# The u and v table blocks of a decoder layer, loaded in two halves by SyncE's and ScalarE's queues

## What was changed

From block 6 on, SyncE loads only partitions 0 to 63 of a block and ScalarE issues the load of partitions 64 to 127 in its own queue, at the end of its step n, for block n + 4, after a wait that both low halves of block n + 1 are made. That is the block whose slot is refilled. Blocks 2 to 5 are loaded by SyncE in two parts. The landing semaphore now counts 32 for a block. (TS is 64, P is 128, F_U is 120.)

```diff
--- before.py
+++ after.py
@@ -475,7 +475,7 @@
 
 
         def hi_block(act, b):
-            act.wait_ge(block_landed[b % 3], 16 * (b // 3 + (b % 3 == 2)))
+            act.wait_ge(block_landed[b % 3], 32 * (b // 3 + (b % 3 == 2)))
             nc.scalar.activation(whi[:, b % 2 * D:(b % 2 + 1) * D], slots[b % 3], ACT.Copy).then_inc(hi_done, 2)
 
         def lo_part(dve, b, parts):
@@ -487,9 +487,16 @@
             nc.vector.tensor_tensor(lows[b % 2][:, at], *(t[:, at] for t in halves), ALU.subtract).then_inc(lo_done, len(parts))
 
         B_LAST = B_U + B_V - 1
+        SHARED_FROM = 6
+
+        def load_rest(act, b):
+            if SHARED_FROM <= b <= B_LAST:
+                src = u_blocks[b] if b < B_U else v_blocks[b - B_U]
+                act.wait_ge(lo_done, 2 * F_U + 2 * (b - 3) + 2)
+                act.dma_start(slots[b % 3][TS:P, :], src[TS:P, :]).then_inc(block_landed[b % 3], 16)
 
         def last_hi_half(act, z):
-            act.wait_ge(block_landed[B_LAST % 3], 16 * (B_LAST // 3 + (B_LAST % 3 == 2)))
+            act.wait_ge(block_landed[B_LAST % 3], 32 * (B_LAST // 3 + (B_LAST % 3 == 2)))
             nc.scalar.activation(last_hi[:, z * HALF:(z + 1) * HALF], slots[B_LAST % 3][:, z * HALF:(z + 1) * HALF],
                                  ACT.Copy).then_inc(hi_done, 1)
 
@@ -526,7 +533,10 @@
                     load(i * 4 + (4 + s), s)
 
             def load_block(b):
-                sp.dma_start(slots[b % 3], u_blocks[b] if b < B_U else v_blocks[b - B_U]).then_inc(block_landed[b % 3], 16)
+                src = u_blocks[b] if b < B_U else v_blocks[b - B_U]
+                sp.dma_start(slots[b % 3][0:TS, :], src[0:TS, :]).then_inc(block_landed[b % 3], 16)
+                if b < SHARED_FROM:
+                    sp.dma_start(slots[b % 3][TS:P, :], src[TS:P, :]).then_inc(block_landed[b % 3], 16)
 
             def load_gates(p):
                 sp.dma_start(gate_in[p % 2], gates_at[:, 2 * p:2 * p + 2, :].rearrange("p c t -> p (c t)")
@@ -1276,6 +1286,7 @@
                 route_helps(n)
                 if n == B_U - 1:
                     gelus(n - 1)
+                load_rest(act, n + 4)
 
             weight_hi(1, 1)
 
@@ -1289,6 +1300,7 @@
                 if c == 0:
                     act.wait_ge(row_used, ROWS)
                     A(dots, dots, ACT.Gelu).then_inc(dots_act, 1)
+                load_rest(act, B_U + c + 4)
             act.wait_ge(row_used, 2 * ROWS)
             for j in range(2):
                 act.wait_ge(low_products, j + 1)
```

## The computation

```python
def peer(h, w_query, sub_keys, expert_u, expert_v):
    ...
    gate = jax.nn.softmax(best, axis=-1)
    ...
    def chunk(args):
        tc, ec, gc = args
        u_sel = expert_u[ec]
        a = jax.nn.gelu(jnp.einsum('cd,chkd->chk', tc, u_sel).astype(jnp.float32), approximate=False)
        w = (gc * a).astype(tc.dtype)
        return jnp.einsum('chk,chkd->cd', w, expert_v[ec])
```

## Baseline

| | value |
|---|---|
| median of 3 | 1956.75 us |
| profiled execution: its time, its span | 1958.53 us, 1956.5 us |
| TensorE busy, whole span | 1941.3 us (99%) |
| VectorE, ScalarE, GpSimd busy | 1664.2 us (85%), 1121.8 us (57%), 659.6 us (34%) |
| 850 to 1100 us: TensorE, VectorE, ScalarE busy of 250 us; DMA share | 249.67, 243.75, 153.82; 0.96 |
| SyncE's queue (q1) | 414.05 MB, 57.9% of 16 engines' span |
| GpSimd's queue (q0) | 149.49 MB, 22.9% |
| ScalarE's wait for blocks of u and v to land, 850 us to the end | 13.8 + 11.1 + 10.1 + 7.9 = 42.9 us |

### Profiler output for the unedited kernel

One profiled execution on the slowest core, in us unless ns is written; L12 is line 12 of the kernel. 1 busy time (PEld: TensorE's weight loads), 2 busy tenths in 40 slices (PEclk: granted clock), 3 DMA queues, 4 the chain that ended last, 5 costly groups with the idle time before them and its releaser, 6 DMA issues.

```text
span 1956.5 us, 32644 instructions
## 1 busy us (share of the span) xinstructions
PE 1941.3 (99%) x11722; PEld 1764.6 (90%) x11722; DVE 1664.2 (85%) x2523; ACT 1121.8 (57%) x1588; POOL 659.6 (34%) x409
## 2 busy tenths in 40 slices
PE   9999999999999999999999999999999999999998
PEld 8899989998989888999999999999888888888886
DVE  8777778777888777999999999988888988888887
ACT  7665556555677455666565666645555545554554
POOL 0201110011000001877777777675222221223220
PEclk9999999999999999999999999999999999999999
DMA  6745654566455556999999999999999999999997
GB/s 238 254 162 193 203 193 159 185 204 197 157 177 188 185 184 228 333 338 343 327 345 339 335 339 356 328 364 344 359 379 375 382 378 378 380 375 376 376 380 246
DMA packets 137575, 566.50 MB, mean 290 GB/s; under 512 B 44008, under 2 KB 52080, under 8 KB 88112
## 3 DMA queue, kind: packets, MB, share of 16 engines
q1 hardware_dynamic: 87296, 414.05, 57.9%
q0 software_dynamic: 49936, 149.49, 22.9%
q10 hardware_dynamic: 288, 2.36, 0.3%
HBM read 548.31 MB, written 16.88 MB: 289 GB/s over the span
## 4 chain that ended last, share of the span: by engine, by line
PE 90%; DVE 4%; DMA 3%; ACT 1%; issue 1%; SPq 0%; DVEq 0%; ACTq 0%
PE psum L925 27%; PE psum L617 15%; PE psum L902 15%; PE psum L907 10%; PE psum L621 8%; PE psum L603 3%; PE psum L602 3%; PE psum L607 3%; DMA arena<-u_cols 1%; DMA raw<-v_rows 1%; ACT whi L479 1%; DVE wlo L487 1%; DVE xr L487 1%; DVE arena L1813 1%; PE psum L797 1%
## 5 line engine op out<-in xcount | busy, mean ns | idle before, releaser
L473 DVE TENSOR_TENSOR wlo<-raw,whi 128x1024 fp32r<-128x1024 f32 x242 | 296.2, 1232 | 111.7 <-PE psum L621 74.5
L902 PE MATMUL psum<-xr,whi 128*128 128x384 f32 x2048 | 381.0, 337 | 2.2 <-ACT whi L479 2.2
L925 PE MATMUL psum<-whi,xr 128*128 128x512 f32 x1512 | 363.8, 389 | 1.5 <-DVE psum L1916 0.9
L902 PEld LDWEIGHTS psum<-xr,whi 128*128 128x128 f32 x2048 | 351.1, 188 | 3.0 <-ACT whi L479 2.7
L925 PEld LDWEIGHTS psum<-whi,xr 128*128 128x128 f32 x1512 | 283.4, 188 | 61.7 <-DVE psum L1916 1.3
L479 ACT ACTIVATE whi<-raw 128x2048 fp32r<-128x2048 f32 x168 | 321.0, 1911 | 25.0 <-DMA raw<-v_rows 13.8
L617 PE MATMUL psum<-xr,whi 128*128 128x512 f32 x1296 | 330.2, 397 | 0.4 <-issue 0.4
L466 ACT ACTIVATE whi<-raw 128x1024 fp32r<-128x1024 f32 x244 | 250.4, 1053 | 104.1 <-DMA raw<-stream 47.9
L1364 POOL DMA_INDIRECT arena<-v_rows,small x64 | 143.8, 2247 | 395.4 <-DVE arena L1825 391.9
L617 PEld LDWEIGHTS psum<-xr,whi 128*128 128x128 f32 x1296 | 232.4, 189 | 44.3 <-issue 0.8
L487 DVE TENSOR_TENSOR wlo<-raw,whi 128x1024 fp32r<-128x1024 f32 (+1 forms) x126 | 197.7, 1574 | 26.5 <-issue 21.8
(11 more groups left out here) (282 smaller groups left out, 3228.3 us busy)
## 6 DMA issues: line engine op xcount, KB each, us to landing
raw<-stream SPq DMA_DIRECT2D x244, 512.0 KB, 3.3
raw<-v_rows SPq DMA_DIRECT2D x85, 1024.0 KB
raw<-u_cols SPq DMA_DIRECT2D x84, 1024.0 KB
arena<-v_rows SPq DMA_DIRECT2D x43, 1024.0 KB
arena<-u_cols SPq DMA_DIRECT2D x42, 1024.0 KB
gates<-arena POOLq DMA_DIRECT2D x8, 1536.0 KB, 9.6
small<-gates SPq DMA_DIRECT2D x62, 192.0 KB
arena<-x_t SPq DMA_DIRECT2D x4, 544.0 KB, 6.8
```

Source lines behind the costliest of these rows:

```text
L473: nc.vector.tensor_tensor(wlo[:, k % 2 * HALF:(k % 2 + 1) * HALF], raw[:, s * HALF:(s + 1) * HALF], f(whi[:, s * HALF:(s + 1) * HALF]), AL ...
L902: mm(bank(at, 0, 2 * TD), hi_w[:, c * P:(c + 1) * P], z_all[:, :, c, 0:TD // TS, :], start=c == 0, stop=False)
L925: last = mm(at[:, (b * 4 + j * 2 + n) * 512:(b * 4 + j * 2 + n + 1) * 512], weights, src, start=begin, stop=end, skip_group_check=True)
```

## Measured

Change in run time: +28.0%.

The changed kernel takes 2498.09 us, the median of 4 runs (2495.3 to 2521.01), against 1954.8 us for the kernel before in the same number of runs. The ratio is 1.2801, with a 95% interval of 1.2757 to 1.2845. The profiled execution took 2496.94 us, with a span of 2494.9 us.

A forecast was written before the change was run, and what follows sets the result against it. TensorE was taken to bound the kernel from about 850 us on, with DMA nearly as full. 1956.75 - 2.7 = 1954 us at best, plus perhaps 1 us given back: 1955 us, 8 times in 10 between 1949 and 1966.

The forecast's parts named there:

- The bytes stay the same: Loads of table blocks: the bytes do not change, only who asks for the second 64 partitions, and when.
- TensorE bounds, the DMA engines are nearly as full, but just in time is enough: From about 850 us on: TensorE busy 247.22 of 250 us in u, DMA engines 0.98 full, tables arriving just in time.
- The capped gain of 2.7 us: TensorE's waits for late copies, 2.7 us in three places, are the most the change can save: 1954 us at best.
- a free lateness of 2.5 us: Copies are due about one block minus their own 1.91 us before TensorE wants them, so some 2.5 us late is free.
- the rest would cancel within 0.3%: Later second halves and a larger table share from a second hardware queue cancel within the slack; within 0.3%, chance 0.62.
- ScalarE reaches the new issue only after its copy, 1.1 to 1.7 us later: ScalarE is in its copy from 1000.99 to 1002.90 us, then issues, so the second half leaves 1.1 to 1.7 us later.
- The strongest way to the other side: ScalarE's waits delay its next issues; one block in six of 250 holds TensorE 0.5 us: about 1976 us; slower, chance 0.22.

The follow-up runs named there:

- experiments 2 and 3: Changed kernel, two queues, halves written to even and odd partitions: 2 reads the matching rows, 1960.83 us; 3 reads the first and last 64 rows, 1958.27 us.

## Review

### Why the prediction was wrong

The change had SyncE load partitions 0 to 63 of each 1 MB block of u and v and ScalarE partitions 64 to 127. The prediction was 1955 us, from 1949 to 1966; measured were 2498.09 us against 1954.8, a ratio of 1.2801 (1.2757 to 1.2845).

**The main cause.** The changed kernel is 28% slower because a transfer that writes 64 neighbouring partitions on one side of partition 64 moves at about 0.6 of the rate of one spread over all 128, and the DMA engines, at a share of 0.98, had no room for that. Between 900 and 1300 us SyncE's queue moved 91.15 MB in 59.8% of the 400 us of 16 DMA engines in the kernel before, which is 23.8 GB/s an engine; in the changed kernel it moved 32.61 MB in 35.2%, which is 14.5 GB/s. With both halves in SyncE's queue alone the kernel took 2505.96 us at 14.8 GB/s; with the two queues kept and even partitions given to one, odd ones to the other, it took 1960.83 us. With the halves written to even and odd partitions but read from the first and last 64 rows it took 1958.27 us, and with even and odd rows written to the first and last 64 partitions 2527.76 us. So it is the destination's partitions, not the queue, the issuer, the size, the time of issue or the place in HBM.

The two engine rates, for 512 KB on one side and 1 MB over all 128 partitions, stand at 14.5 / 23.8 = 0.61. That the place of the cut counts, experiments 5 and 6 show: with SyncE loading partitions 32 to 95 and ScalarE the rest, in two transfers of 32 partitions, the kernel took 2308.61 us, against 2493.34 us for transfers of the same sizes cut at 64 and 96. So not any 64 neighbours are slow, though SyncE's queue moved at 17.4 GB/s an engine there and not at 23.8. Running the two halves at once gains little: two queues took 2498.09 us and one queue 2505.96. Nor must one transfer span all 128 partitions: those of 64 even and 64 odd ones moved 349 GB/s in the u stretch against 350 before. What in the chip sets the two sides of partition 64 apart, and why the transfer across it stays below 23.8, no run shows.

**"The bytes stay the same", and so the sum.** The prediction held that the change alters only who asks for the second 64 partitions, and when, and so took a 512 KB half to be half the work of 1 MB. This step failed. The bytes were the same, 566.5 MB, but their rate was not: 350 GB/s became 238 among the blocks of u, 380 became 239 among those of v. No term of the sum had a rate in it, so none could show the loss.

**"TensorE bounds, the DMA engines are nearly as full, but just in time is enough".** As a reading of the kernel before it was right: TensorE busy 247.22 of 250 us, DMA share (the mean busy share of the 16 DMA engines) 0.98. What was not drawn from it is that with a share of 0.98 nothing is left for a lower rate. TensorE needed 4.64 us for a block of u; a third less rate must come out as time beyond that, and it did, at 6.49 us a block: the chain that sets the end went from 90% TensorE to 61% DMA.

**The capped gain of 2.7 us and a free lateness of 2.5 us.** The prediction let the kernel gain at most the 2.7 us that TensorE had waited for late copies, and took some 2.5 us of lateness to be free. Neither could be put to the test in the change itself. With even and odd partitions, where the rate was whole, the rest of the change (second queue, two transfers, issue by ScalarE) came to 1.0032 of the time before (1.0017 to 1.0047), about 6 us more. ScalarE's waits for blocks rose there from 42.9 us to 36.8 + 18.5 + 11.4 + 2.6 = 69.3 us and TensorE stayed at 247.65 busy of 250 us. TensorE's wait for late copies was 0.8 + 0.5 = 1.3 us there, against 2.7 + 0.7 = 3.4 us before, so the later copies did go into free time. Still the expected gain of 1 to 3 us was not there, and that the rest would cancel within 0.3% was close. Which part of it costs these 6 us was not tried, and the two profiled spans, 1957.3 and 1956.5 us, do not show it.

**"ScalarE reaches the new issue only after its copy, 1.1 to 1.7 us later".** Wrong in its mechanism: three issues of the changed kernel at about 1200 us start 0.02 to 0.06 us after the copy has begun (1199.63 after 1199.61 us). They do leave late, 0.72, 1.43 and 2.85 us after SyncE's half of the same block, but what holds them is the wait for a block to land that stands ahead of the copy, not the copy's 1.91 us. The delay had no part in the outcome that shows, since with SyncE as the only issuer of both halves the kernel took 2505.96 us, within 8 us of the change.

**The strongest way to the other side.** The prediction's way to a slower kernel was that ScalarE's waits for late blocks delay its next issues and lateness feeds on itself, with 1976 us. It was on the right side, with the wrong cause and a 26th of the size: 21 us over its 1955, against 543 measured.

**Where the 538 us of the two spans show.** TensorE's idle time rose from 15.2 to 367.9 us and its busy time from 1941.3 to 2127.0 us. Most of the second goes with its clock: the granted clock was 1.00 through the kernel before and 0.86 to 0.92 in the stretches from 850 us on, for it stood at 0.50, half the clock, in 65 stretches there, 317 us in all. In the 10 us ahead of such a stretch TensorE had stood idle for 3.2 us in the mean, against 2.1 us in an average 10 us from 850 us on (gaps over 0.3 us). From 1100 to 1350 us a matmul took 200.86 us / 1232 = 163 ns where it had taken 247.22 / 1724 = 143, 1.14 times as long, and a clock of 0.90 would make it 1 / 0.90 = 1.11 times (an estimate). Two groups of sixteen matmuls of the changed kernel, the first at a granted clock of 0.50 after a wait of 7.47 us, the second at 1.00:

```profile
869.71 5.49 PE L912 MATMUL psum<-xr,whi 128*128 128x384 f32 x16 [7.47 <-ACT whi L479]
...
877.17 2.97 PE L912 MATMUL psum<-xr,whi 128*128 128x384 f32 x16
```

This reads as a consequence and not as a cause of its own: the DMA share stood at 0.99 to 1.04 in every stretch from 850 us on while TensorE idled, and the kernels at the full rate were granted 1.00: the one before, at 350 GB/s in the u stretch, and experiments 2 and 3, at 349 and 352. No run held the clock up with slow transfers.

### What to carry to other kernels

If a load must be cut, give each part interleaved partitions, as the even and odd halves here, which cost 0.3%, and do not cut it at partition 64, which cost 28% (a cut by columns was not run here): of a transfer ask first which partitions it writes, then how many bytes it has. Where the DMA share is near 1, as the 0.98 here, put a rate into the sum of any change that reshapes transfers, even if a compute engine is the bound and no byte is added. If one engine's transfers are to be shared between two queues, try both halves on the old queue first; that run tells shape from queue.

### What the runs showed of the hardware

- The slow transfers also slow what runs beside them. GpSimd's indirect transfers had the same destinations as before, yet between 900 and 1300 us a DMA engine moved 45.09 MB / (0.368 x 6400 us) = 19.1 GB/s for them in the kernel before and 31.39 / (0.354 x 6400) = 13.9 GB/s with both halves in SyncE's queue. It is their large packets that slow down: the 8 KB ones took 335 ns in the mean before and 499 then, the 4-byte ones 26 and 25.
- ScalarE can issue a transfer while the copy ahead of it is still at work: in the rows at about 1200 us 0.02 to 0.06 us after its start, with 1.91 us of copy to run. From 860 us on 165 of 240 issues came within 0.1 us of a copy's start, the others later. An issue took 0.47 us, and SyncE's half 0.47 us too, where SyncE's whole block took 0.33 us.
- A second hardware queue changes the sum of the rates little: 349 GB/s with two and 350 with one in the u stretch when each transfer is spread over the 128 partitions; 238 with two and 243 with one (1100 to 1350 us) when they are halved at 64.
